# A recurrence whose sum over heads moves from the end of one step to the start of the next

**Trace summary.** The page is one execution under the profiler, slowest core; times in us unless marked ns, Lnnn a source line. Parts: engine busy times, 40 slices in busy tenths (PEclk is TensorE's granted clock), DMA queues, the critical chain, the costliest instruction groups (busy, mean ns, idle before and its releaser), DMA issues. The chain is left out here.

```text
span 2348.5 us, 38503 instructions
## 1 busy us (share of the span) xinstructions
PE 2241.6 (95%) x16391; PEld 1827.5 (78%) x16391; DVE 999.2 (43%) x1598; ACT 851.6 (36%) x1510; POOL 247.4 (11%) x314
## 2 busy tenths in 40 slices
PE   8999999999999999968889999999999989999997
PEld 7777677888888887756668888888877778888886
DVE  5343336444344345445356443334443345333333
ACT  5443443333232244234234222222455534222223
POOL 4000000100000011012225000001322114000001
PEclk9999999999999999978999999999999999999998
DMA  5312123233333223100013333332342022333320
GB/s 164 90 55 54 46 72 99 64 108 90 92 97 90 81 74 98 55 12 4 4 38 86 92 110 95 90 98 76 75 87 65 10 81 84 97 99 99 99 81 37
DMA packets 346629, 178.83 MB, mean 76 GB/s; under 512 B 44054, under 2 KB 340164, under 8 KB 346460
## 3 DMA queue, kind: packets, MB, share of 16 engines
q1 hardware_dynamic: 344428, 171.54, 26.0%
q0 software_dynamic: 2032, 4.85, 0.8%
HBM read 171.35 MB, written 2.11 MB: 74 GB/s over the span
## 5 line engine op out<-in xcount | busy, mean ns | idle before, releaser
L431 DVE TENSOR_TENSOR w_lo<-w,w_hi 128x1024 fp32r<-128x1024 f32 (+2 forms) x327 | 401.0, 1229 | 429.5 <-ACT w_hi L424 429.2
L448 PE MATMUL bank<-act_hi,w_hi 128*128 128x512 f32 (+1 forms) x1480 | 568.4, 384 | 12.1 <-DVE act_lo L1053 5.2
L450 PE MATMUL bank<-act_hi,w_lo 128*128 128x512 f32 (+1 forms) x1480 | 547.6, 370 | 0.0
L449 PE MATMUL bank<-act_lo,w_hi 128*128 128x512 f32 (+1 forms) x1480 | 547.1, 370 | 0.0
L424 ACT ACTIVATE w_hi<-w 128x1024 fp32r<-128x1024 f32 (+2 forms) x328 | 336.9, 1029 | 360.3 <-PE bank L450 250.3
L448 PEld LDWEIGHTS bank<-act_hi,w_hi 128*128 128x128 f32 x1480 | 281.3, 190 | 70.7 <-issue 17.4
L450 PEld LDWEIGHTS bank<-act_hi,w_lo 128*128 128x128 f32 x1480 | 281.1, 190 | 53.0
L449 PEld LDWEIGHTS bank<-act_lo,w_hi 128*128 128x128 f32 x1480 | 281.7, 190 | 45.6 <-issue 1.0
L448 PE MATMUL bank<-hid_hi,w_hi 128*128 128x512 f32 (+1 forms) x560 | 209.3, 374 | 0.0
L450 PE MATMUL bank<-hid_hi,w_lo 128*128 128x512 f32 (+1 forms) x560 | 206.8, 369 | 0.0
L449 PE MATMUL bank<-hid_lo,w_hi 128*128 128x512 f32 (+1 forms) x560 | 206.6, 369 | 0.0
(11 more groups left out here) (463 smaller groups left out, 2900.0 us busy)
## 6 DMA issues: line engine op xcount, KB each, us to landing
w<-in_ffn_w_gate_up SPq DMA_DIRECT2D x88, 512.0 KB, 3.8
w<-in_w_in SPq DMA_DIRECT2D x41, 512.0 KB, 3.8
w<-in_w_up SPq DMA_DIRECT2D x32, 512.0 KB, 4.0
w<-in_w_down SPq DMA_DIRECT2D x32, 512.0 KB, 3.9
w<-in_ffn_w_down SPq DMA_DIRECT2D x32, 512.0 KB, 4.0
w<-in_even_w_in SPq DMA_DIRECT2D x28, 512.0 KB, 3.8
w<-in_ffn_w_down SPq DMA_DIRECT2D x16, 384.0 KB, 3.4
w<-in_w_out SPq DMA_DIRECT2D x8, 512.0 KB, 3.8
```

The costliest lines, as they stand in the source:

```text
L431: e.tensor_tensor(w_lo[:, 0:part.n], w.raw[part.g % w.LOADS][:, 0:part.n], w_hi[:, 0:part.n].bitcast(F32), ALU.subtract).then_inc(w.lo.sem, 1)
L448: e.matmul(s.acc, *first, start=(k == 0), stop=False)
L449: e.matmul(s.acc, *second, start=False, stop=False)
L450: last = e.matmul(s.acc, *third, start=False, stop=(k == kt - 1))
```

**Timings so far.**

| | us |
|---|---|
| median of 3 runs | 2352.88 (2349.97 to 2354.13) |
| the profiled execution | 2350.55 |
| its span | 2348.5 |
| TensorE matmuls busy in the span | 2241.6 (95%) |
| VectorE, ScalarE, GpSimd busy | 999.2, 851.6, 247.4 |
| TensorE busy from 1015 to 1030 us, of 15 | 5.77 |
| TensorE busy from 1030 to 1050 us, of 20 | 14.63 |
| TensorE busy from 1050 to 1090 us, of 40 | 30.86 |
| TensorE busy from 1090 to 1130 us, of 40 | 34.52 |
| granted TensorE clock in these four stretches | 0.71, 0.50, 0.88, 0.84 |

**Reference program.**

```python
def rwkv7_scan(r, w, k, v, a_vec, b_vec):
    # S_t = S_{t-1} diag(w_t) + (S_{t-1} a_t) b_t^T + v_t k_t^T ;  y_t = S_t r_t
    ...
y = rwkv7_scan(r_h, heads(decay, RW_N), k_h, v_h, -kk, kk * a_h)
...
bonus = jnp.sum(r_h * k_h * rw_r_k, -1, keepdims=True) * v_h
o_b = ((heads(y, RW_N) + bonus).reshape(B, S, RW_W) * g).astype(x.dtype)
```

**Patch.**

`bonus_sums(p)` is called one step later, for `chain`, right behind `chunk_products(p)`, and VectorE's product with v stands behind `matrices(p)`, in a function of its own; the two in front of the loop for pair 0 move into the first step. The lists of names, from which the values waited for are counted, follow. The same instructions run, as often as before.

```diff
-                        (0, each("G")), (1, both("X16")), (0, each("F")), (2, ["BONUS"]), (0, ["Y"]),
+                        (0, each("G")), (1, both("X16")), (0, each("F")), (0, ["Y"]),
...
 tail, chain, ahead = pair(0), pair(1), pair(2)
                 if chain is not None:
                     chunk_products(chain)
+                    bonus_sums(chain)
                 if tail is not None:
                     begin(tail)
...
                 if tail is not None:
                     additions(tail)
-                if ahead is not None:
-                    bonus_sums(ahead)
                 if tail is not None:
                     outputs(tail)
                 else:
...
             norm_roots(0)
-            bonus_sums(0)
             over_steps(step)
...
                 dve.mark(tt(ar[p % 2][:, 1, :], rw[:, p, :], Ew[:, :], ALU.mult), f"rh.{p}")
+
+            def bonus(p):
                 e.wait_ge(*pe.of(f"BONUS.{p}"))
                 dve.mark(tt(o[:, o_at + p, :], ready_bank[:, :], rw[:, 8 + p, :], ALU.mult), f"BONUS.{p}")
...
                 if chain is not None:
                     matrices(chain)
+                    bonus(chain)
                 if tail is not None:
                     score_masks(tail)
```

More of the change, by code:

```diff
@@ L2284, in rwkv_chunks_stage @@
     low_of = lambda *pairs: [f"{s}.{p}" for p in pairs for s in ("LW", "LA")]
-    pe_names = in_order((1, ["MT0", "MT1"]), (0, ["TA", "TB"] + both("BA") + both("KAa")), (1, both("M2", "T2")),
+    pe_names = in_order((1, ["MT0", "MT1", "BONUS"]), (0, ["TA", "TB"] + both("BA") + both("KAa")), (1, both("M2", "T2")),
                         (0, both("KAb") + ["TK", "TV"]), (1, both("M4", "TX4")), (2, ["NORM"]), (0, both("AV")),
                         (1, both("M8", "TX8")), (0, ["LG"] + both("P")), (1, both("M16", "X8")), (0, ["Q"]), (2, ["ROOT"]),
-                        (0, each("G")), (1, both("X16")), (0, each("F")), (2, ["BONUS"]), (0, ["Y"]),
-                        first=low_of(0, 1) + ["NORM.0", "ROOT.0", "BONUS.0"], second=low_of(2, 3))
-    dve_names = in_order((1, both("M", "T") + both("X1")), (0, both("BA") + both("KAa")), (1, both("T2")), (0, both("KAb")),
+                        (0, each("G")), (1, both("X16")), (0, each("F")), (0, ["Y"]),
+                        first=low_of(0, 1) + ["NORM.0", "ROOT.0"], second=low_of(2, 3))
+    dve_names = in_order((1, both("M", "T") + both("X1") + ["BONUS"]), (0, both("BA") + both("KAa")), (1, both("T2")), (0, both("KAb")),
                          (2, ["kk0", "t"]), (1, both("T4", "X2")), (2, ["kx", "scan"]), (1, both("T8", "X4")),
                          (2, ["last", "NORM", "inverse"]), (1, both("X8")), (0, ["Q"]), (2, ["kk", "ah", "bb", "bh"]),
-                         (0, each("G")), (1, both("X16")), (2, ["rk", "rh", "BONUS"]),
+                         (0, each("G")), (1, both("X16")), (2, ["rk", "rh"]),
                          first=["low_a"] + [f"{s}.0" for s in ("kk0", "NORM", "inverse", "scan", "t", "kx", "last", "kk", "ah",
-                                                               "bb", "bh", "rk", "rh", "BONUS")])
+                                                               "bb", "bh", "rk", "rh")])
     act_names = in_order((0, ["TA", "TB"]), (1, both("M2")), (0, ["TK", "TV"]), (2, ["sq"]), (1, both("M4")), (0, both("AV")),
```

**Effect.** Change in run time: -0.35%.

| | before | after |
|---|---|---|
| median, us | 2352.88 (9 runs) | 2345.54 (9 runs) |
| ratio, 95% interval | | 0.9965, 0.9956 to 0.9975 |
| profiled execution, us | 2350.55 | 2344.36 |
| span of it, us | 2348.5 | 2342.3 |

The kernel became faster by 0.35%, 8.2 us by the ratio (5.9 to 10.4), 7.3 us by the medians; 3.7 us were forecast. One of the nine runs after ran at a mean granted clock of 0.564 and took 3591 us; the ratio leaves it out.

The account below looks back on a forecast made before the run. The prediction took the recurrence's chain between TensorE and VectorE as the bound, with TensorE not saturated. Gains of 1.2, 3.0 and about 0 us make 4.2; less 0.5 for issue stalls gives 2349.2 us, range 2345.0 to 2353.5.

Parts of the forecast that it names:

- First pair: First step: chunk products no longer stand behind the bonus sum, so the first level of the inverse starts 1.2 us earlier.
- End of the first step: TensorE's 3.02 us wait for the second pair's sum input goes, the 1.39 us sum is paid later; net gain about 3.0 us.
- Later steps: Sum starts with no wait before it and only changes sides of the chunk products: about 0, perhaps 0.2 us each.
- Issue stalls: TensorE stalls placed by its instruction stream may grow as waits shrink; 0.5 us taken off the gain.
- Some 1.5: First pair: us that the chunk products were taken to last, from about 1027.95, before the sum follows.
- sum of the waits: Gain from waiting that disappears at the first pair and the end of the first step: 4.2 us.
- faster by over 0.2%: Outcome for the whole kernel, chance 0.36, against 0.59 for within 0.2% and 0.05 for slower.

**Why the prediction had the waits and missed the clock.**

The main cause of the 0.35% (8.2 us, 5.9 to 10.4): TensorE runs more of the work of the recurrence's first step at its upper clock, and in two places of that step it no longer stands still for the input of a sum that nothing urgent needs. Count in the traces before and after from the start of the VectorE instruction that makes the last operand of the first pair's chunk products (1027.24 us before) to the transposes with which TensorE begins the second step: 33.25 us became 25.18, that is 8.07 less. All counts from here on start at this instruction. The same 861 matmuls kept TensorE busy for 23.45 us before and 18.32 after, at a mean granted clock of 0.58 and 0.78: 5.1 us less. Waits for other engines fell from 5.46 to 1.03 us: 4.4 less. Stalls that no wait explains (issue) grew from 4.34 to 5.83 us: 1.5 given back. Moving the first pair's sum alone brought 0.18% (3.37 us at the transposes, 3.6 of it less busy time: the 1.2 us of waits that it saved went into 1.4 us of longer stalls), moving the others 0.20% (4.43 us, 1.6 of it less busy time).

**First pair, 1.2 us forecast.** The forecast said: the chunk products start at once, the sum follows, and the first level of the inverse starts about 1031.5 us. It started at 1031.54, 1.30 us earlier by the count above. Right. But the forecast carried 1.2 us on to the end unchanged, and with this pair alone moved the gain was 3.33 us at the norm sums of the second pair, some 5 us further on, and 4.2 us in the time. The missing term is the clock: 32 matmuls of the first level took 0.45 us where they took 0.65, at a granted clock of 1.00 where it had been 0.50. Behind the norm sums a clock that stayed up to about 1042 us brought only 0.12 us more: two stalls between them and the end of the levels took 4.12 us in all where they had taken 2.25.

**End of the first step, 3.0 us forecast.** The forecast took out a wait of 3.02 us and let four products, the low-rank rates that stood behind the sum, start 4.4 us earlier, with 1.39 us for the sum paid behind them. All of that happened. The rates were priced at the 3.37 us that they had taken, and they took 2.24; the sum took 1.13 instead of 1.39, at a granted clock of 0.93 from 1048 to 1052 us and 1.00 behind it. From the start of the old wait (1051.63, where the matmuls before it end) to the transposes it was 8.86 us and became 4.52 (1047.98 to 1052.50), that is 4.34 us less. This is no chance of one trace: in the five traces of kernels in which the rates stand right behind the levels they took 2.15 to 2.51 us, and in the three in which they stand behind the wait 3.37 to 3.79. With the sum left in its step and only the rates put ahead of it, the transposes came 3.74 us earlier, the time fell by 0.14%, and 0.59 us of the wait were left: most of the gain here comes from filling the wait, and the sum need not move for it.

**Later steps, about 0 forecast.** Borne out as far as runs can tell: with only the second pair moved the ratio was 0.9982 and with pairs 1 to 3 moved 0.9980, and from the transposes to the end of the recurrence traces of kernels with and without the later sums moved lie in one band (124.5 to 128.1 us).

**Issue stalls, 0.5 us taken off.** They did grow, by 1.5 us in the first step. In the matmuls of the levels alone they were 9.3 us in all before and 11.9 after, from the first pair to the end of the recurrence. The term had the right sign, and the size was too small. The rows tell more. In the first step of both traces there are 126 recorded matmuls from one stall to the next, and the stalls end 3.9 to 4.8 us apart. The two such stretches that both traces have, from the end of the stall ahead of the norm sums on, took 8.67 us together before and 8.41 after, although more of their matmuls ran at the upper clock. So these stalls go by the number of instructions, and what the upper clock saved there mostly turned into stall. Something ahead of TensorE with a pace of its own would explain it; what it is no run here shows.

**The step that failed** is the pricing of moved work by the durations it had in the trace before. "Some 1.5", "1.39" and "3.37" were durations at the clock of that place and that moment, and the rest of the first step's matmuls was taken to last as long as before, a term of nothing. That term was 5.1 us in the traces, more than the waits. The sum of the waits, forecast as 4.2 us, was right (4.4 measured), and the stalls took 1.5 us instead of 0.5. The forecast 3.7 us was less than half of the 8.2 measured, and "faster by over 0.2%", which came about, had been given the smaller chance, 0.36. That the range held the time, 2345.5 us, half a microsecond above its lower edge of 2345.0, was luck: nothing in the working led to a gain of that size.

That the clock's part is there on average, and not only in one trace of each kernel, is shown by the mean granted clock that each timed run has. It was 0.9771 in 35 runs of the kernel before on one chip and 0.9768 in 23 on another, 0.9792 in 12 runs with only the first pair's sum moved, 0.9794 in 12 with the change whose first sum stood behind the first level, and 0.981 in the eight with the change. It stayed at 0.9773 with pairs 1 to 3 moved and came to 0.9779 with the second pair alone, 0.9779 with the rates put first and 0.9782 with a useless product added (standard errors 0.0003 to 0.0007). As an estimate, with the two levels at 0.5 and 1.0, 0.001 of this mean over 2350 us is 4.7 us spent at the lower level, so the kernel before spent some 108 us there, the one with the first pair's sum moved 98, and the change 90. The first step alone accounts for as much: 28 us at the lower level in the trace before, 11 after. How many of the 8.2 us this is worth on average stays open, since the split into 5.1, 4.4 and 1.5 us is from one trace of each. Nor can these two traces place the whole 8.2 us: at the end of the recurrence they differ by 5.4, and the stages behind it, which no kernel here changed, lasted from 1161.8 to 1165.2 us in the eight traces.

What raised the clock at the first pair is settled in part only. With chunk products, sum and level in one run without a break (the change, and the first pair alone) it rose near 1031.5 us. With a useless product put into the break of the kernel before it rose near 1034. With the break it stayed low up to 1050 us in three traces (before, pairs 1 to 3 moved, second pair alone), rose near 1037 in a fourth, after the sum that stood behind the first level, and near 1031, for some 3.4 us, in a fifth, whose program up to there is that of the kernel before. So the break does not decide it: in that fifth trace the clock rose ahead of the break, and the runs with the sum behind the first level, break included, had as high a mean clock (0.9794) as those without the break (0.9792). What the runs with a raised mean have in common is that the first pair's chunk products no longer stand behind the sum; why that raises the clock is not shown. The Trainium skill, "TensorE: Matmul & The Clock Gate", Part 1, section "What's actually happening", says of the warm-up that "it's run-variable": the same kernel can start with different numbers of slow matmuls. The traces show the like in the middle of a kernel: the kernel before and the one with the rates swapped have equal programs here, and 0.65 against 0.45 us for the first level's matmuls.

**What to carry to other kernels.**

An in-order engine that waits for the input of an unimportant instruction holds up everything behind it: look for rows of the timeline that end in a bracket with a wait and whose product nobody needs soon, and put them behind work that is ready, or put ready work in front of them. Where a stretch of small matmuls runs at the lower clock, work out the forecast a second time with the durations of the upper level (0.45 against 0.65 us for 32 matmuls here), and widen the range by that difference instead of adding it as certain; here the matmuls of the step ended up 5.1 us shorter, where the waits gave 4.4. And read a single trace's end with care: here the later steps alone spread by 3.6 us between kernels whose later steps hardly differ.

**What was not expected of the hardware.**

The clock could be at its upper level while TensorE idled (0.92 in a stretch with 1.35 of 4 us busy) and at the lower one with it busy for 3.5 of 4 us. A faster clock was partly eaten by stalls that no wait in the profile explains: the same stall took 0.66 us behind matmuls at the lower clock and 1.13 at the upper, in programs equal up to there, so that 3.4 us at the upper clock brought 0.16. The clock alone does not set the length of such a stall: with a useless product added ahead of the first level it took 0.64 us at the upper clock.
